# The first stage of a hybrid diffusion step in another order: filter net and folds first, modulations inside the filter transforms

### What does this kernel compute?

```python
# modulation
mod = silu(c) @ w_ada + b_ada                       # shift1, scale1, ... (6 x 1024)
h = rmsnorm(x, norm1_g) * (1.0 + scale1) + shift1   # x: 1024 tokens x 1024
# Hyena filters: a small net, taps, decay, then a transform
h1 = sin(freq * (emb @ w1 + b1))
h2 = sin(freq * (h1 @ w2 + b2))
taps = (h2 @ w3).reshape(L, 2, ORDER, 512) * decay  # forward and backward, two orders
filters = rfft(two_sided(taps))                     # L = 1024
```

### What was edited?

The norm's partial sums go into one bank (a group of 32 rows for each of three column ranges) and no longer into three; the modulation products of all four column blocks go into one bank too, so that one copy and one 128x512 row tile serve all. The weight tiles of the filter net's last layer are loaded early, in two halves. TensorE runs the filter net and the taps of the first pairs, with the sums of squares between them. The rows of 1/rms come after transform unit 0. All sixteen modulation tiles come after units 0 to 4 (4, 3, 3, 3 and 3 of them), each group ahead of the taps of that unit; their turn into columns follows unit 5, and the norm of x starts at unit 6. Their weights have eight slots, four used once and four as a ring, where twelve stood before. SyncE's list still has the loads of all modulation tiles ahead of the stores of the spectra.

```diff
-    Q = 4
-    MOD_TILES, MOD_FREE, MOD_SLOTS = 16, 7, 12
+    MOD_TILES, MOD_ONCE, MOD_RING = 16, 4, 4
+    MODS_OF = {0: range(0, 4), 1: range(4, 7), 2: range(7, 10), 3: range(10, 13), 4: range(13, 16)}
+    MOD_TURN = 5
+    NORM_AT = 6
...
+        ws_at = [lo_at + 4096 * s for s in range(3)] + [gap_at] + [st.place() + 4096 * s for s in range(3)] + [g.o_at]
         st.sb("wsown", [P, 3, 2, 512])
         ws = [st.over(f"ws{s}", at, [P, 2, 512]) for s, at in enumerate(ws_at)]
+        assert ob_at + 4 * x_row <= st.place() and row_at + 2 * x_row <= h_at
+        sq_at = [ob_at + x_row * k for k in range(4)] + [g.o_at, st.place(), row_at, row_at + x_row]
...
+        def mod_slot(n):
+            return n if n < MOD_ONCE else MOD_ONCE + (n - MOD_ONCE) % MOD_RING
+
+        def mod_loaded(n):
+            return 16 * (1 if n < MOD_ONCE else (n - MOD_ONCE) // MOD_RING + 1)
+
+        def mod_tile(n):
+            return n % 4, n // 4
...
             def load_mod(n):
-                if n >= MOD_SLOTS:
-                    sp.wait_ge(mod_mm, n - MOD_SLOTS + 1)
-                elif n == MOD_FREE:
+                if n == 0:
                     sp.wait_ge(net_mm, 2)
-                elif n == MOD_FREE + 1:
+                elif n == 1:
                     sp.wait_ge(net_h, 4)
-                elif n == MOD_FREE + 3:
-                    sp.wait_ge(w3_sum, 2)
-                sp.dma_start(ws[n % MOD_SLOTS][:], g.d["w_mod1"][n]).then_inc(mod_in[n % MOD_SLOTS], 16)
+                elif n == MOD_ONCE:
+                    sp.wait_ge(sq_mm, 5)
+                elif n >= MOD_ONCE + MOD_RING:
+                    sp.wait_ge(mod_mm, n - MOD_RING + 1)
+                q, kk = mod_tile(n)
+                sp.dma_start(ws[mod_slot(n)][:], g.d["w_mod1"][q * (MOD_TILES // 4) + kk]).then_inc(mod_in[mod_slot(n)], 16)
+
+            def load_w3(o):
+                sp.dma_start(w3_raw[:, :, o], g.d["filt_w3"][:, :, o]).then_inc(w3_in[o], 16)
+
+            def load_decay(p):
+                sp.dma_start(decay[:, 2 * p:2 * p + 2], g.d["decay"][:, 2 * p:2 * p + 2]).then_inc(decay_in[p], 16)
+
+            def load_x(k):
+                sp.dma_start(x[k][:], g.d["xT"][k]).then_inc(x_in[k], 16)
 
             for dst, src in ((emb, g.d["emb"]), (w1, g.d["filt_w1"]), (vec, g.d["filt_vec"]), (w2, g.d["filt_w2"])):
                 sp.dma_start(dst[:], src).then_inc(net_in, 16)
+            load_w3(0)
             for dst, src in ((cond, g.d["cond_cols"]), (lam, g.d["lam"])):
                 sp.dma_start(dst[:], src).then_inc(cond_in, 16)
-            for k in range(KD):
-                sp.dma_start(x[k][:], g.d["xT"][k]).then_inc(x_in[k], 16)
-            sp.dma_start(w3_raw[:], g.d["filt_w3"]).then_inc(w3_in, 16)
-            for p in range(PAIRS):
-                sp.dma_start(decay[:, 2 * p:2 * p + 2], g.d["decay"][:, 2 * p:2 * p + 2]).then_inc(decay_in[p], 16)
+            load_decay(0)
             sp.dma_start(bias[:], g.d["hy_bias"]).then_inc(bias_in, 16)
-            for n in range(MOD_FREE):
+            for k in range(4):
+                load_x(k)
+            load_decay(1)
+            for k in range(4, KD):
+                load_x(k)
+            load_decay(2)
+            load_decay(3)
+            load_w3(1)
+            for n in range(MOD_ONCE):
                 load_mod(n)
             sp.dma_start(g.silu[:], g.d["cond_rows"]).then_inc(rows_in, 16)
             sp.dma_start(wf[:], g.d["wf"]).then_inc(wf_in, 16)
+            for n in range(MOD_ONCE, MOD_ONCE + MOD_RING):
+                load_mod(n)
             for dst, src in ((g.bada, g.d["b_ada"]), (g.n1, g.d["n1"]), (g.n2, g.d["n2"]), (g.fg, g.d["fg"]),
                              (g.subln, g.d["subln"]), (g.sel, g.d["sel"])):
                 sp.dma_start(dst[:], src).then_inc(late_in, 16)
             for o in range(2):
                 sp.dma_start(g.spec[o, 0, 0:1, 1, :], g.d["none"]).then_inc(nothing, 16)
-            for n in range(MOD_FREE, MOD_SLOTS):
-                load_mod(n)
             for dst, src in zip(g.consts, (g.d["conv"], g.d["mask_own"], g.d["q_cos"], g.d["q_sin"])):
                 sp.dma_start(dst[:], src).then_inc(g.const_in, 16)
-            for n in range(MOD_SLOTS, MOD_TILES):
+            for n in range(MOD_ONCE + MOD_RING, MOD_TILES):
                 load_mod(n)
             for n in range(2 * R):
...
             def square_sum(k):
 
                 pe.wait_ge(squared, k + 1)
-                rows_ = slice(32 * (k % Q), 32 * (k % Q) + 32)
                 for i, (at, m) in enumerate(ROW_BANKS):
-                    mm = pe.matmul(late_bank[i][rows_, 0:m], g.ones[:, 0:32], sq[k][:, at:at + m], start=k < Q, stop=k >= Q)
+                    mm = pe.matmul(sum_bank[32 * i:32 * i + 32, 0:m], g.ones[:, 0:32], sq[k][:, at:at + m], start=k == 0,
+                                   stop=k == KD - 1)
                 mm.then_inc(sq_mm, 1)
 
             def token_sum():
 
-                pe.wait_ge(sq_out, len(ROW_BANKS))
+                pe.wait_ge(sq_out, 2)
+                pe.wait_ge(done, 2)
                 for n, (at, m) in enumerate(TILES):
-                    mm = pe.matmul(sum_bank[0:m, n:n + 1], r[:, at:at + m], part[:], start=True, stop=True)
+                    i = at // 512
+                    some = slice(0, 64) if i < 2 else slice(64, 96)
+                    mm = pe.matmul(bank[2][0:m, n:n + 1], rr[some, at % 512:at % 512 + m], part[some, i:i + 1], start=True,
+                                   stop=True)
                 mm.then_inc(summed, 1)
 
             def rows():
 
                 pe.wait_ge(rstd, 1)
+                pe.wait_ge(mixed, 2 * PAIRS)
                 for n, (at, m) in enumerate(TILES):
-                    mm = pe.matmul(bank[n // 4][:, at % 512:at % 512 + m], rt[0:m, n:n + 1].to_broadcast([m, P]),
+                    mm = pe.matmul(late_bank[n // 4][:, at % 512:at % 512 + m], rt[0:m, n:n + 1].to_broadcast([m, P]),
                                    g.ident[0:m, 0:m], start=True, stop=True)
                     if n % 4 == 3 or n == len(TILES) - 1:
                         mm.then_inc(rows_mm, 1)
 
-            def mod_unit(n):
-
-                q, kk = divmod(n, MOD_TILES // 4)
-                if n == 0:
+            def mod_units(some):
+
+                if 0 in some:
                     pe.wait_ge(silu_cols, 1)
-                if kk == 0 and q < NB:
-                    pe.wait_ge(rows_out, q + 1)
-                pe.wait_ge(mod_in[n % MOD_SLOTS], 16 * (n // MOD_SLOTS + 1))
+                for n in some:
+                    pe.wait_ge(mod_in[mod_slot(n)], mod_loaded(n))
                 for i in range(2):
-                    k = 2 * kk + i
-                    rows_ = slice(32 * (k % Q), 32 * (k % Q) + 32)
-                    mm = pe.matmul(mod_bank(q)[rows_, 0:512], silu[:, k:k + 1].to_broadcast([P, 32]), ws[n % MOD_SLOTS][:, i],
-                                   start=k < Q, stop=k >= Q)
-                mm.then_inc(mod_mm, 1)
+                    for n in some:
+                        q, kk = mod_tile(n)
+                        k = 2 * kk + i
+                        mm = pe.matmul(sum_bank[32 * q:32 * q + 32, 0:512], silu[:, k:k + 1].to_broadcast([P, 32]),
+                                       ws[mod_slot(n)][:, i], start=k == 0, stop=k == KD - 1)
+                        if i:
+                            mm.then_inc(mod_mm, 1)
 
             def mod_turn():
 
-                pe.wait_ge(mod_out, 4)
+                pe.wait_ge(mod_out, 1)
                 for n in range(16):
-                    mm = pe.matmul(sum_bank[:, n:n + 1], mod_row[:, n // 4, P * (n % 4):P * (n % 4 + 1)], part[:], start=True,
-                                   stop=True)
+                    mm = pe.matmul(sum_bank[:, n:n + 1], mod_row[:, P * (n % 4):P * (n % 4 + 1)], part[:, n // 4:n // 4 + 1],
+                                   start=True, stop=True)
                 mm.then_inc(mod_turned, 1)
 
             def half_taps(hp):
 
                 s, i = divmod(hp, 2)
                 o, p = divmod(s, PAIRS)
-                if o == 0 and hp < 2:
+                if hp == 0:
                     pe.wait_ge(w3_sum, 1)
+                    pe.wait_ge(net_h, 3)
+                elif hp == PAIRS:
+                    pe.wait_ge(net_h, 4)
                 elif hp == 2 * PAIRS:
                     pe.wait_ge(w3_sum, 2)
+                    pe.wait_ge(rows_out, len(ROW_BANKS))
...
-                        pe.wait_ge(mod_out, n + 1)
+                        pe.wait_ge(var, 1)
...
             pe.matmul(bank[2][:, 0:4 * HD], g.ones[0:1, :], lam[:], start=True, stop=True).then_inc(lam_mm, 1)
-            for k in range(3):
-                square_sum(k)
             for i in range(len(NET)):
                 layer(1, i)
-            for k in range(3, KD):
-                square_sum(k)
-            token_sum()
-            half_taps(0)
-            half_taps(1)
-            pe.wait_ge(net_pre, 2 * len(NET))
```

(183 more changed lines are left out.)

### Where does the old version spend its time?

The page is one execution under the profiler, slowest core; times in us unless marked ns, Lnnn a source line. Parts: engine busy times, 40 slices in busy tenths (PEclk is TensorE's granted clock), DMA queues, the critical chain, the costliest instruction groups (busy, mean ns, idle before and its releaser), DMA issues. The chain is left out here.

```text
span 991.5 us, 13487 instructions; the slowest of 8 cores (979.2 to 991.5 us)
## 1 busy us (share of the span) xinstructions
PE 911.6 (92%) x5170; PEld 754.9 (76%) x5170; DVE 639.1 (64%) x976; ACT 358.6 (36%) x577; POOL 115.3 (12%) x156
## 2 busy tenths in 40 slices
PE   6889989998999989999999979999879987999996
PEld 2324447887888978888888857888668986999995
DVE  4678847869643465666567645776665258799652
ACT  5411523435434124342343243121111055677530
POOL 0335200121100000000000000341232000000000
PEclk9989999999999999999999976999999997999998
DMA  8952744895555333322431336697496777577720
GB/s 254 323 198 91 218 185 142 275 289 204 189 191 185 123 126 98 96 91 81 117 107 49 93 136 223 194 293 197 135 316 221 243 259 254 174 260 253 275 81 29
DMA packets 57783, 180.19 MB, mean 182 GB/s; under 512 B 8374, under 2 KB 13976, under 8 KB 57208
## 3 DMA queue, kind: packets, MB, share of 16 engines
q1 hardware_dynamic: 42904, 125.21, 39.0%
q0 software_dynamic: 14816, 54.12, 17.7%
HBM read 156.74 MB, written 17.67 MB: 176 GB/s over the span
## 5 line engine op out<-in xcount | busy, mean ns | idle before, releaser
L143 DVE TENSOR_TENSOR sequence_wlo<-sequence_raw,sequence_whi 128x1024 fp32r<-128x1024 f32 x52 | 63.1, 1221 | 49.2 <-ACT sequence_whi L138 49.2
L2153 DVE TENSOR_TENSOR tl_wlo<-hy_raw,tl_whi 128x1024 fp32r<-128x1024 f32 x72 | 86.6, 1220 | 5.2 <-ACT tl_whi L2100 5.2
L2100 ACT ACTIVATE tl_whi<-hy_raw 128x1024 fp32r<-128x1024 f32 x72 | 75.6, 1051 | 27.5 <-PE weights_b L113 15.9
L138 ACT ACTIVATE sequence_whi<-sequence_raw 128x1024 fp32r<-128x1024 f32 x52 | 54.5, 1057 | 77.3 <-PE own_u L104 40.7
L457 PE MATMUL st_b<-st_fold,st_tab 128*128 128x512 f32 x136 | 67.2, 649 | 8.9 <-POOL st_fold L348 4.6
L102 PE MATMUL at_proj<-sequence_whi,sequence_hhi 128*128 128x256 f32 x224 | 65.7, 293 | 4.3 <-DVE at_v L1495 4.3
L1462 DVE TENSOR_REDUCE at_nmax<-at_s 86x1 f32<-86x1280 f32 x32 | 46.1, 1481 | 31.8 <-PE at_s L1313 31.8
L1409 ACT ACTIVATE at_e<-at_s,at_nmax 86x1280 f32<-86x1280 f32 x32 | 42.3, 1321 | 59.2 <-DVE at_nmax L1462 59.2
L103 PE MATMUL at_proj<-sequence_wlo,sequence_hhi 128*128 128x256 f32 x224 | 63.3, 283 | 0.0
L104 PE MATMUL at_proj<-sequence_whi,sequence_hlo 128*128 128x256 f32 x224 | 63.2, 282 | 0.0
L457 PEld LDWEIGHTS st_b<-st_fold,st_tab 128*128 128x128 f32 x136 | 27.4, 207 | 46.0 <-issue 44.7
(11 more groups left out here) (300 smaller groups left out, 2312.8 us busy)
## 6 DMA issues: line engine op xcount, KB each, us to landing
hy_raw<-in_w_tail SPq DMA_DIRECT2D x84, 512.0 KB, 5.0
hy_tab<-in_hy_tab POOLq DMA_DIRECT2D x44, 512.0 KB, 5.5
sequence_raw<-in_w_inputs SPq DMA_DIRECT2D x36, 512.0 KB, 5.5
st_ws<-in_w_mod SPq DMA_DIRECT2D x16, 512.0 KB, 12.1
ip_wa<-in_w_adaT POOLq DMA_DIRECT2D x16, 512.0 KB, 6.8
sequence_raw<-in_w_kv SPq DMA_DIRECT2D x16, 512.0 KB, 4.2
at_wa<-in_w_adaT POOLq DMA_DIRECT2D x16, 512.0 KB, 4.6
s_spec<-st_ob SPq DMA_DIRECT2D x28, 256.0 KB, 3.2
```

Of the source, the lines that this page charges most:

```text
L138: act.activation(g.w_hi[:, j % SLOTS], g.raw[j % RAW][:], ACT.Copy).then_inc(g.hi_done, 1)
L143: pool.tensor_tensor(g.w_lo[:, j % SLOTS], g.raw[j % RAW][:], g.w_hi[:, j % SLOTS], ALU.subtract).then_inc(g.lo_done, 1)
L2100: act.activation(w_hi[(j - WHOLE) % SLOTS][:], raw[j % RAW][:], ACT.Copy).then_inc(hi_done, 1)
L2153: dve.tensor_tensor(w_lo[s][:], raw[j % RAW][:], w_hi[s][:], ALU.subtract).then_inc(lo_done, 1)
```

### What were the times without the change?

| | |
|---|---|
| time, median of 2 runs | 994.09 us (992.13 to 996.05) |
| profiled execution | 993.34 us |
| its span, slowest core (core 2) | 991.5 us (cores: 979.2 to 991.5) |
| TensorE busy over the span | 911.6 us (92%) |
| VectorE busy | 639.1 us (64%) |
| ScalarE busy | 358.6 us (36%) |
| GpSimd busy | 115.3 us (12%) |
| 0 to 40 us: TensorE busy, DMA | 36.1 of 40 us; 239 and 326 GB/s |
| 60 to 80 us: TensorE busy, granted clock | 17.0 of 20 us; 0.83 |

### Faster or slower?

The edit cost 1.3% of the run time.

| | before | after |
|---|---|---|
| time, median | 995.35 us (19 runs) | 1007.78 us (20 runs) |
| ratio | | 1.0134, 95% interval 1.0103 to 1.0165 |
| profiled execution, slowest core's span | 991.5 us (core 2) | 998.6 us (core 1) |
| first transform starts, median of 8 cores | 62.95 us | 56.2 us |
| last transform matmul starts, median of 8 cores | 150.6 us | 165.95 us |

The medians are of all runs, and the ratio leaves out those in which the cores of one die ran slow; 1.34% is 13.4 us. The first transform starts 6.75 us earlier and the last one 15.35 us later, so the stretch of the transforms has grown by 22.1 us. From the start of the last transform matmul to the end, the kernel before took 832.35 us and the changed one 830.35 us (medians of the 8 cores, one execution each), so the loss is all made in the first stage.

What follows compares the result with a forecast made beforehand. The filter chain was taken to bound the kernel up to the first transform, TensorE from there to the taps at 93.36 us. Terms: -14.5 + 9 + 7.5 = +2 us on 994.09 us, so 996 us, range 986 to 1002 us.

Steps and rivals of the forecast that it cites:

- The sign: Whole kernel: forecast slightly slower, 996 us against 994.09 us; chance of within 2% 0.95, slower by over 2% 0.03.
- the wait for the late store: Behind unit 3: an evacuation waits for the first spectrum store, then VectorE's pair and TensorE's next taps; 7.5 us idle TensorE.
- the earlier start: Up to the first transform: net ends near 22 us, pairs follow at once, first transform near 48.5 us, 14.5 us earlier.
- The moved work: On TensorE's bounded stretch after the first transform starts: rows 2.5 us and twelve modulation tiles 6.4 us, together about 9 us.
- The way in which the prediction could have ended not slower: At the first store: most of the 7.5 us wait does not appear, 5.5 us net gain, 987 us; no separate chance given.

### Why was the prediction wrong?

The change was slower by 1.34% (1.0103 to 1.0165), 13.4 us; 996 us had been forecast, 2 us slower than 994.09 us, within 986 to 1002 us. The sign and the wait for the late store were right; the earlier start was not, and the loss has two causes of about one size. One is a store that SyncE issues too late, the other a first fold that GpSimd does too late. With both put right and nothing else changed, the kernel took 1.0004 (0.9979 to 1.0029) of the time of the kernel before.

- **The first cause, foreseen: the first store of a spectrum stands in SyncE's list behind the load of the last modulation tile, which comes due only behind transform unit 3.** Its evacuation buffer is missing, VectorE waits 15.42 us for it, and TensorE 9.96 us for VectorE (core 1; 9.7 to 11.4 us over the cores). With the stores issued between the loads and nothing else changed, the kernel went from 1.0134 to 1.0060 of the time before, 7.4 us back. In the kernel before, one wait that holds the first store behind unit 3 cost 7.8 us (ratio 1.0078) by itself.
- **The size of that term: 7.5 us forecast.** The gap was 9.96 us, and behind it the taps took 3.79 us at a granted clock of 0.50 in place of 1.99 us at 1.00, so 11.8 us. The clock had been left out of the sum. Not all of it is to be had back: with the stores between the loads, TensorE waits 6.0 us in all for modulation weights in the median of the cores, 1.6 us in the changed kernel, as the ring has four slots.
- **The step that failed, and the second cause: the prediction had the four pairs follow the filter net at once, with the same 25.9 us and 1 us more, so that the first transform would start at 48.5 us, 14.5 us earlier.** The net did end early, and VectorE's first pair began at 22.43 us, as forecast. But the first transform started at 56.2 us (median of the cores), 6.75 us earlier than before, not 14.5 us. GpSimd's list has a wait for a load and five table issues ahead of its first fold. In the kernel before that was free: the load landed at 25.55 us, and GpSimd, done with its issues, then stood another 9.45 us for VectorE (core 1). The change brought the fold forward and at the same place put a wait for the last tile of x, which held GpSimd until 31.95 us, where the fold could have begun at 25.40 us, as it did when it was put first. This cost VectorE 7.59 us on core 1 and about 4.8 us in the median. A sigmoid behind the sums of squares cost it another 4.88 us on core 1 (4.4 to 5.9 us over the cores). With the first fold put ahead of that wait the kernel went from 1.0134 to 1.0058, 7.6 us back, and the first transform started at 51.75 us; VectorE's wait for the sigmoid was then 3.2 us on every core, about the 3.25 us that were still missing to 48.5 us.
- **The moved work: 9 us forecast.** The rows took 2.5 us and the four groups of products that were not there before 1.85 us each, 9.9 us. The price of 1.06 us for two tiles did not hold for groups of three. With half of every product left out, the kernel with the stores between the loads and the first fold first was 3.1 us faster, of 4.3 us of product time; the interval allows anything from none to all of it. That this work costs nearly its full time is thus likely and not shown.
- **The way in which the prediction could have ended not slower, a store that overtakes the loads or a pair that is ready early, did not come.** The store was issued at 93.58 us and released VectorE 6.5 us later.

The sum with measured sizes: -6.75 us (start) + 9.9 us (moved work) + 11.8 us (gap and clock) + 1.6 us (two waits for modulation weights on core 1) = 16.6 us, against 15.35 us measured at the last transform and 13.4 us at the end. The change also won something that the prediction had not counted: behind the turn of the modulations into columns, TensorE's transforms were slow in the kernel before, 6.60 us for 8 instructions or 0.83 us each, and took 0.46 us each in the changed kernel. Core 1, before and after:

```profile
84.83 6.60 PE L457 MATMUL st_b<-st_fold,st_tab 128*128 128x512 f32 x8
```

```profile
117.72 25.96 PE L492 MATMUL st_b<-st_fold,st_tab 128*128 128x512 f32 x56
```

With the stores between the loads and the first fold first, the first transform starts 10.75 us before that of the kernel before, and the time is level (1.0004). So the loss is those two waits. That the 10.75 us are spent on the moved work (9.9 us) and on waits for weights (5.6 us) is a reading of the traces and not shown by a run.

### What carries over to other kernels?

When work is moved within a hand-made schedule, read every engine's list, the DMA issuers' too, for waits and issues that stand ahead of what now comes early, those that the change itself puts there among them: a place in the list that was free in the old order becomes the limit in the new one, and an early start won on one engine counts only up to the next such wait. A load that waits for a late consumer must not stand ahead of the stores whose buffers that consumer's chain needs; issue DMAs in the order in which their conditions come true. Price a gap on TensorE as the idle time and what the lower clock behind it costs.

### What did the runs show of the hardware?

- After a gap of 9.96 us the granted clock of TensorE was 0.50 for the next 3.8 us (1.2 GHz), and after 4.83 us of idling, in the kernel before with its first store held, the taps took 3.79 us as well: the price behind the gap, 1.8 us, was the same for half the gap.
- VectorE's subtraction of two 128x512 tiles took 0.69 us while GpSimd was held and 1.76 us with a fold running on GpSimd beside it (26.68 us in the changed kernel, 27.64 us with the first fold moved ahead, both core 1). GpSimd's instruction ran from 27.13 to 28.84 us, and VectorE's ended 0.56 us behind it. So GpSimd's late fold gave a little back: VectorE was through with its first pair at 28.73 us beside a held GpSimd, and at 31.30 us beside a folding one. The Trainium skill, "SBUF — State Buffer", "SBUF: two separate sides", has VectorE and GpSimd share a port pair, which one of them takes for a whole instruction when VectorE reads two inputs from there; the trace agrees.
